# First projection of a two-block transformer kernel: the last two weight strips cut at 512 and 232 columns in place of 372 and 372

**Trace summary.** The page is one execution under the profiler, slowest core; times in us unless marked ns, Lnnn a source line. Parts: engine busy times, 40 slices in busy tenths (PEclk is TensorE's granted clock), DMA queues, the critical chain, the costliest instruction groups (busy, mean ns, idle before and its releaser), DMA issues.

```text
span 1429.0 us, 21022 instructions
## 1 busy us (share of the span) xinstructions
PE 1412.5 (99%) x7707; PEld 1185.2 (83%) x7707; DVE 874.1 (61%) x1660; ACT 668.1 (47%) x1179; POOL 614.3 (43%) x435
## 2 busy tenths in 40 slices
PE   9999999999999999999999999999999999999998
PEld 7888789878778888889997787888888888888886
DVE  4344995565763363852566677862273878777776
ACT  5354455567573343353433567763234433323342
POOL 5433554444353444154443366653416332333330
PEclk9999999999999999999999999999999999999999
DMA  6322433203102675869672210004275433333221
GB/s 210 97 74 86 137 101 88 75 12 94 45 1 62 218 242 187 289 194 316 234 240 74 75 31 1 2 2 162 94 235 185 135 106 104 107 106 107 88 88 59
DMA packets 89114, 170.30 MB, mean 119 GB/s; under 512 B 7031, under 2 KB 22978, under 8 KB 89026
## 3 DMA queue, kind: packets, MB, share of 16 engines
q1 hardware_dynamic: 79298, 140.72, 31.3%
q10 hardware_dynamic: 9728, 28.39, 5.5%
HBM read 148.12 MB, written 20.97 MB: 118 GB/s over the span
## 4 chain that ended last, share of the span: by engine, by line
PE 93%; DVE 3%; ACT 1%; issue 1%; DMA 1%; POOL 0%; SPq 0%; POOLq 0%; DVEq 0%; ACTq 0%
PE bank L1050 59%; PE bank L1743 9%; PE bank L1328 5%; PE bank L1320 5%; PE bank L1112 4%; PE bank L1142 4%; PE bank L973 3%; PE bank L1144 1%; PE bank L1010 1%; DMA raw<-in_w_in 1%; PE bank L1731 1%; PE bank L1562 0%; DVE xt_lo L3008 0%; DVE proj L2996 0%; PE bank L1262 0%
## 5 line engine op out<-in xcount | busy, mean ns | idle before, releaser
L808 POOL TENSOR_TENSOR w_lo<-raw,w_hi 128x1024 fp32r<-128x1024 f32 (+3 forms) x185 | 436.5, 2370 | 492.5 <-ACT w_hi L1819 492.3
L1819 ACT ACTIVATE w_hi<-raw 128x1024 fp32r<-128x1024 f32 (+3 forms) x189 | 191.1, 1015 | 376.1 <-DMA raw<-in_w_in 176.8
L1050 PE MATMUL bank<-xt_hi,w_hi 128*128 128x512 f32 x560 | 221.4, 395 | 0.9 <-ACT proj L1916 0.9
L1050 PE MATMUL bank<-xt_hi,w_lo 128*128 128x512 f32 x560 | 218.2, 390 | 0.0
L1050 PE MATMUL bank<-xt_lo,w_hi 128*128 128x512 f32 x560 | 218.0, 389 | 0.0
L1050 PE MATMUL bank<-w_hi,xt_hi 128*128 128x512 f32 (+2 forms) x520 | 191.2, 368 | 0.0
L1050 PE MATMUL bank<-w_lo,xt_hi 128*128 128x512 f32 (+2 forms) x520 | 189.2, 364 | 0.0
L1050 PE MATMUL bank<-w_hi,xt_lo 128*128 128x512 f32 (+2 forms) x520 | 189.2, 364 | 0.0
L1050 PEld LDWEIGHTS bank<-xt_hi,w_hi 128*128 128x128 f32 x560 | 105.2, 188 | 24.5 <-issue 2.5
L1050 PEld LDWEIGHTS bank<-xt_hi,w_lo 128*128 128x128 f32 x560 | 105.1, 188 | 22.3
L1050 PEld LDWEIGHTS bank<-xt_lo,w_hi 128*128 128x128 f32 x560 | 105.2, 188 | 21.5 <-issue 0.5
(11 more groups left out here) (457 smaller groups left out, 2948.2 us busy)
## 6 DMA issues: line engine op xcount, KB each, us to landing
raw<-in_w_in SPq DMA_DIRECT2D x72, 512.0 KB, 3.6
raw<-in_w_ff SPq DMA_DIRECT2D x36, 512.0 KB, 3.7
quarter_b<-in_w_ff SPq DMA_DIRECT2D x28, 512.0 KB, 3.4
raw<-in_w_in SPq DMA_DIRECT2D x24, 392.0 KB, 4.5
w_hi<-sums_hi SPq DMA_DIRECT2D x16, 512.0 KB, 5.9
w_lo<-sums_lo SPq DMA_DIRECT2D x16, 512.0 KB, 6.8
raw<-in_w_branch SPq DMA_DIRECT2D x12, 512.0 KB, 3.7
chunk_a<-in_w_out ACTq DMA_DIRECT2D x12, 512.0 KB, 4.9
```

The lines of the kernel that those rows point to most:

```text
L808: pool.tensor_tensor(w_lo[:, slot, 0:halves, 0:width], raw[:, slot, 0:halves, 0:width], w_hi[:, slot, 0:halves, 0:width].bitcast(F32), ALU ...
L1050: ins = pe.matmul(o, lhs, rhs, start=st and j == 0, stop=en and j == 2)
L1819: act.activation(w_hi[:, slot, 0:halves, 0:width], raw[:, slot, 0:halves, 0:width], ACT.Copy)\
```

**Starting point.**

- median of 3: 1430.41 us (1428.9 to 1432.27)
- profiled execution: 1430.88 us, span 1429.0 us
- TensorE matmul: 1412.5 us busy, 99% of the span
- TensorE weight load: 1185.2 us, 83%
- VectorE / ScalarE / GpSimd: 61% / 47% / 43%
- DMA: 170.30 MB, mean 119 GB/s
- granted TensorE clock: 0.999 (full: 2.4 GHz)
- the chain of work that ended last: TensorE 93%, VectorE 3%, ScalarE 1%, DMA 1%, issue 1%

**Task.**

```python
h = rms_norm(x, g_norm[layer])
proj = h @ w_in[layer]                 # 512 x 1024 times 1024 x 7912
(q_a, k_a, v_a, q_i, k_i, w_i, z_a, c_q, c_kv, k_rope, z_b, q_m, z_m,
 gate_logits) = jnp.split(proj, split_at, axis=-1)
```

**Modification.** The list of column edges is another one: the second-to-last of the ten (strip 10, columns from 4096) now takes 512 columns, 4096 to 4607, and the last (strip 11) takes 232, 4608 to 4839. Their DMAs, roundings, matmuls and copies follow the width. The numbers of strips, pairs, matmuls, copies and waits, and their order, stay as they are.

```diff
 IN1_AT, IN1_COL, MEM_AT = (0, 1, 2, 3, 4, 5, 8, 9, 10, 11), (3, 4, 0, 1, 2, 5, 6, 7, 8, 9), (6, 7)
-IN1_EDGES = [S * k for k in range(9)] + [4 * S + GATES // 2, GATES]
+IN1_EDGES = [S * k for k in range(10)] + [GATES]
```

**Estimate beforehand.** TensorE was taken to set the pace, busy without a gap through both strips, 96 matmuls each. Terms: +5.4 - 4.4 + 0.7 = +1.7 us, so 1432.0 us, 8 times in 10 between 1429.6 and 1434.0.

**After the run.** Run time stayed within half a per cent, up by 0.16%.

| | before | changed |
|---|---|---|
| median | 1430.36 us (14 runs, 1428.9 to 1432.27) | 1433.30 us (14 runs, 1431.21 to 1435.32) |
| ratio | | 1.0016, 95% interval 1.0009 to 1.0022 |
| profiled execution | 1430.88 us, span 1429.0 | 1433.77 us, span 1432.0 |
| TensorE busy | 1412.5 us | 1414.2 us |
| ScalarE's waits for `w_in` in front of `w_hi` | 176.8 us | 181.6 us |

What follows compares the result with a forecast made beforehand.

Steps and rivals of the forecast that it cites:

- The first of the two strips grows by 5.4 us, all of it on the path: Second-to-last strip, TensorE: 96 matmuls each 0.057 us longer at 512 columns instead of 372, +5.4 us, paid in full.
- The last one shrinks by 5.9 us of matmuls: Last strip, TensorE: 96 matmuls each 0.061 us shorter, at an assumed 0.109 us for 232 columns, 5.9 us less.
- Of the shrinkage 1.5 us turn into more waiting: Last strip's end: 24 matmuls behind the slot's release save 1.5 us that becomes waiting; only 4.4 us come back.
- 0.7 us of stalls: Transposes interleaved in the last strip: ScalarE empties a wider strip (0.55 us more) just before theirs; estimated +0.7 us.
- The way named to a clearly slower kernel: Last strip: ScalarE's row cannot go faster, the strip keeps its length, 5.4 us stays, about 1435.8 us; over 0.2% slower: 0.18.

**Why the prediction was right, and where its terms were off.**

The prediction was +1.7 us, 1432.0 in a range to 1434.0, on the reasoning that widening the second-to-last strip is paid in full while narrowing the last one is repaid only in part. Measured were +2.9 us (1430.36 to 1433.30 us, interval +1.3 to +3.1 us), in the range and in the direction. The traces show +2.0 us over the two strips. The main cause is as predicted: TensorE waits in front of the next strip until a weight pair has landed and been rounded and ScalarE, in that order, has emptied four PSUM banks, and the matmuls saved beside that chain became waiting, 0.9 us before and 2.7 us after. This was shown by taking the chain apart: with the four copies moved ahead of the rounding, the changed kernel took 1431.42 us against 1431.33 us of the kernel before on the same chip, and with that swap in both kernels the change cost 0.9 us (1.0 us in the traces, instead of 2.0).

Point by point:

- "The first of the two strips grows by 5.4 us, all of it on the path." Right. With that strip alone widened the two strips took 5.8 us more in the trace, 0.4 of it a longer wait, and the kernel 6.2 us more.
- "The last one shrinks by 5.9 us of matmuls", at an estimated 0.109 us for a matmul of 232 columns. It was 0.1117 us, so 5.6 us. The estimate came from the spacing at 256 columns with too steep a slope below it. The saving was 0.3 us too large.
- "Of the shrinkage 1.5 us turn into more waiting." This was the term for the matmuls behind the release of the slot that the awaited weight pair lands in. The mechanism was right, and the wait grew by 1.8 us: 1.2 us because TensorE had less work beside the chain (5.5 us instead of 6.7), and 0.6 us because the DMA took 5.08 us in this execution (4.83 in another) where 4.49 was assumed. With the last strip alone narrowed, of 5.6 us of matmuls 4.2 came off the strip, with a DMA of 4.52 us and a wait of 2.3 us, and 2.8 off the time.
- "0.7 us of stalls" at the transposes, from ScalarE's copies being late. It was 0.4 us: 0.2 in one group (1.07 us for eight transposes instead of 0.87) and 0.2 around the last. With the last strip alone narrowed, and so the narrower copies of 1.96 us instead of 2.42 ahead of the transposes, that group took 0.87 us, which fits the reason given.
- These three errors, 0.3 us each, partly cancel: too much saving and too little waiting against too many stalls. That the sum came within 0.3 us of the traces' +2.0 is in part luck, as is the 0.6 us of the DMA, which no term foresaw.
- What was missing: a wait can cost more than its length. In two of the three profiles with 2.3 us or more of waiting in front of the strip, the granted clock behind it fell below 1 (0.68 and 0.71 over 5 us), and the twelve matmuls after the wait took 4.40 and 4.33 us instead of 2.99; with the transposes behind them that is 1.6 us in all. In none of the profiles with a wait of 1.3 us or less did it fall there. Without it the terms add up to +2.0 us in the traces; a loss of 1.6 us in a part of the executions is of the size that leads from there to the measured +2.9. Each run's mean granted clock points the same way. Of the 25 runs of the changed kernel 14 have 0.998 or 0.997, of the 48 runs of the kernel before on two chips 11 have 0.998 and none less, and of the 33 runs of the three other kernels with waits of 1.1 us or less nine have less than 0.999. These means also hold the lower clock at the end of every profiled execution (in the kernel before 0.57 over 1426 to 1428 us, with TensorE idle), so they are no count of the falls. That the clock makes up all of the missing 0.9 us is likely, not shown.
- The way named to a clearly slower kernel, that ScalarE's row of copies, roundings and a table load holds the last strip at its old length (1435.8 us), did not come true: the strip went from 22.6 to 19.2 us.

The Trainium skill, in "TensorE: Matmul & The Clock Gate", section "What's actually happening", says that the array's clock has two levels, that the low one, 1.2 GHz, is the default and returns after idling, and that the point at which it changes varies from run to run. The traces agree: the granted clock was 1.00 (2.4 GHz) while TensorE was busy and 0.50 (1.2 GHz) over 260 to 262 us behind a wait of 2.3 us, and in one execution of the changed kernel it did not fall behind a longer wait, 2.7 us. The Trainium skill, in the section "Wait — 56ns, not 53.3ns?" of "TensorE: Matmul & The Clock Gate", gives about 2.5 ns on top of the time of the columns for matmuls back to back; an estimate by it for 232 columns is 99 ns. Here, with a weight load for every matmul, the steps were 227, 170 and 112 ns at 512, 372 and 232 columns, 13 to 15 ns more than the columns take at 2.4 GHz, and the measurement decides.

**What to carry to other kernels.**

With equal work, where a narrow piece stands decides what it is worth. Keep the piece wide that has other latencies to cover, and count as saved only the matmuls that do not run beside a longer chain, here of DMA, rounding and bank copies. When a strip's saving vanishes, look for the engine that works in order and serves the wait. A swap of two of ScalarE's steps, so that it frees banks first, was worth 1.9 us in the changed kernel and brought it back to the time of the kernel before. Moving the narrow piece elsewhere helps only if its new neighbours leave room: in the second-to-last place TensorE waited 1.1 us for it, behind ScalarE's copies, table load and tanh (5.6 us), and the time was that of the kernel before.

**What the runs showed of the hardware.**

- A single TensorE wait inside a kernel that is 99% busy can bring the lower clock for a few microseconds after it. Behind waits of 2.3 and 2.4 us the mean granted clock was 0.68 and 0.71 over 5 us, and 1.6 us were lost; behind one of 2.7 us, in another execution of the changed kernel, it stayed at 1.00. In the kernel with the second-to-last strip alone widened the clock was also 0.50 over 9 to 11 us, behind a wait of 1.6 us near the start.
- Matmuls of 232 columns, each with its own load of 128 columns, start 0.112 us apart, 15 ns more than the columns take at 2.4 GHz, as at 372 columns. So the loads still do not bound them at this width.
- The same load of 512 KB, awaited in front of the next strip, took 4.49, 4.52, 4.83, 4.85 and 5.08 us in five executions.
- The 25 executions of the changed kernel fall into two groups, ten from 1431.2 to 1432.3 us and fifteen from 1433.1 to 1435.3 us. The clock's fall has the size of the step, and the mean granted clock goes with the groups: 0.999 in nine of the ten, 0.998 or 0.997 in thirteen of the fifteen. But the first profile, in the slower group (1433.77 us, clock 0.998), has no fall behind the wait. The part ahead of the two strips also differs between executions: it ended between 222.4 and 224.4 us in the eight profiles. So what parts the groups stays open.
